# Two-block transformer kernel: the first stage with another order of loads, columns and rotation

## The edit

x is loaded by four tiles from SyncE's queue, with the identity ahead of it and the weights behind it. Its tiles are turned one by one during the first column group. The column groups come in the order qa, ka, qb, kb and vb, va, ga; all their banks are copied out by ScalarE. After the fourth group TensorE turns the rotated qa and ka; VectorE starts the rotation when the groups that it needs are there and the zero stores have been done. ScalarE issues the zero stores before its first copy. One of the barriers is gone, and the gate's Silu runs beside the scores.

```diff
-EVEN_WIDTHS = [512] * 5 + [256]
+EVEN_PARTS = [(OFF_QA, 512), (OFF_KA, 512), (OFF_QB, 512), (OFF_KB, 256), (OFF_VA, 512), (OFF_GA, 512)]
+TURNED = 3
 def pe_even(E):
-    pe.wait_ge(K.x_loaded, 16)
+    pe.wait_ge(K.ident_loaded, 16)
+    def turn_x(t):
+        pe.wait_ge(K.x_loaded[t], 16)
+        turned[t] = E.n
+        pe_transposes(E, tile_tasks(K.x, t))
+    turn_x(0)
+    for i, (_, width) in enumerate(EVEN_PARTS):
+        w = pe_weights(E).rearrange("p (k n) -> p k n", k=KD)
+        for t in range(T):
+            if i == 0:
+                if t + 1 < T:
+                    turn_x(t + 1)
+                E.wait_evacuated(turned[t], turned[t] + 2)
...
+            for k in range(KD):
+                mm = pe.matmul(E.bank(n)[:, 0:width], K.xT[:, k, P * t:P * t + P], w[:, k, 0:width], start=(k == 0), stop=(k == KD - 1))
...
+        if i == TURNED:
+            for j in range(2):
+                pe.wait_ge(K.rope_done, j + 1)
+                pe_transposes(E, tasks[RH * j:RH * j + RH])
     pe.wait_ge(K.consts_loaded, 16 * K.CONSTS)
-    n0 = E.n
-    pe_transposes(E, xt_tasks(K.x))
-    E.wait_evacuated(n0, E.n)
-    pe_linear(E, K.xT, EVEN_WIDTHS)
-    E.phase()
-    for i in range(2):
-        pe.wait_ge(K.rope_done, i + 1)
-        pe_transposes(E, tasks[RH * i:RH * i + RH])
     E.phase()
+def even_part_out(E, i, t):
+    off, width = EVEN_PARTS[i]
+    copy_out(E, [(E.K.even.h[:, t, off:off + width], lambda b: b[:, 0:width], "act")])
 def act_even(E):
-    copy_out(E, xt_out(K.xT))
     s.wait_ge(K.rows_zero, 1)
...
-    copy_out(E, linear_out(m.h, EVEN_WIDTHS))
-    E.wait_evacuated(n0, E.n)
-    s.wait_ge(K.rows_stored, 16)
-    s.wait_ge(K.rows_cleared, 16)
-    s.wait_ge(K.images_cleared, 16)
-    E.phase()
-    s.activation(m.ga, m.ga, ACT.Silu)
-    s.wait_ge(K.small_dve, 1)
...
+    copy_out(E, tile_out(K.xT, 0))
+    for i in range(len(EVEN_PARTS)):
+        for t in range(T):
+            if i == 0 and t + 1 < T:
+                copy_out(E, tile_out(K.xT, t + 1))
+            even_part_out(E, i, t)
+        if i == TURNED:
+            copy_out(E, rope_out(m)[0:2 * RH])
...
+        if i == TURNED + 1:
+            for h in range(RH):
+                s.wait_ge(K.decay_exponents, h + 1)
+                s.activation(m.G[:, h, :], m.G[:, h, :], ACT.Exp).then_inc(K.decays_ready, 1)
+    E.wait_evacuated(E.n - 8, E.n)
+    E.phase()
+    s.activation(m.ga, m.ga, ACT.Silu).then_inc(K.gate_ready, 1)
 def dve_even(E):
...
+    v.wait_ge(K.rows_stored, 16)
+    v.wait_ge(K.rows_cleared, 16)
+    v.wait_ge(K.images_cleared, 16)
     v.wait_ge(K.even_loaded, 16 * K.EVEN_DMAS)
...
+        for n in K.even_parts[i]:
+            v.wait_ge(K.bank_evacuated[n % 8], n // 8 + 1)
...
-    copy_out(E, rope_out(m)[0:2 * RH])
-    E.phase()
     for h in range(RH):
...
+    E.phase()
 def pool_even(E):
-    g.dma_start(K.x, d.x[0].rearrange("(t p) d -> p t d", p=P)).then_inc(K.x_loaded, 16)
     g.memset(m.zero, 0.0).then_inc(K.rows_zero, 1)
-    for dst, src in ((K.ident, d.c_ident), (K.ones, d.c_ones), ...
+    for dst, src in ((K.ones, d.c_ones), ...
 def sp_weights(E):
-        sp.wait_ge(K.phase_done, 4 * (5 + layer))
+        sp.wait_ge(K.phase_done, 4 * (4 + layer))
...
-    load_wide(d.w_in_even[0], 0, IN_EVEN)
+    sp.dma_start(K.ident, d.c_ident).then_inc(K.ident_loaded, 16)
+    for t in range(T):
+        sp.dma_start(K.x[:, t, :], d.x[0, P * t:P * t + P, :]).then_inc(K.x_loaded[t], 16)
+    for off, width in EVEN_PARTS:
+        load(d.w_in_even[0][:, off:off + width], KD)
```

More of the change, by code:

```diff
@@ L577, in pe_even @@
     K, m, pe = E.K, E.K.even, E.eng
-    pe.wait_ge(K.x_loaded, 16)
-    pe.wait_ge(K.consts_loaded, 16 * K.CONSTS)
-    n0 = E.n
-    pe_transposes(E, xt_tasks(K.x))
-    E.wait_evacuated(n0, E.n)
-    pe_linear(E, K.xT, EVEN_WIDTHS)
-    E.phase()
-    tasks = rope_tasks(m)
-    for i in range(2):
-        pe.wait_ge(K.rope_done, i + 1)
-        pe_transposes(E, tasks[RH * i:RH * i + RH])
+    pe.wait_ge(K.ident_loaded, 16)
+    tasks = rope_tasks(m)
+    turned = {}
+    def turn_x(t):
[3 more added lines that the diff above has]
+    turn_x(0)
+    K.even_parts = []
+    for i, (_, width) in enumerate(EVEN_PARTS):
+        w = pe_weights(E).rearrange("p (k n) -> p k n", k=KD)
+        K.even_parts.append([])
+        for t in range(T):
[3 more added lines that the diff above has]
+                E.wait_evacuated(turned[t], turned[t] + 2)
+            n = E.take()
+            K.even_parts[i].append(n)
+            E.wait_bank(n)
+            for k in range(KD):
+                mm = pe.matmul(E.bank(n)[:, 0:width], K.xT[:, k, P * t:P * t + P], w[:, k, 0:width], start=(k == 0), stop=(k == KD - 1))
+                if i and t == 0 and k == 0:
+                    mm.then_inc(K.w_used, 1)
+            E.filled(mm, n)
+        if i == TURNED:
+            for j in range(2):
+                pe.wait_ge(K.rope_done, j + 1)
+                pe_transposes(E, tasks[RH * j:RH * j + RH])
+    pe.drain().then_inc(K.w_used, 1)
+    pe.wait_ge(K.consts_loaded, 16 * K.CONSTS)
     E.phase()
@@ L670, in act_even @@
     s.dma_start(K.xs_dram.rearrange("(p r) d -> p r d", r=per), m.zero.unsqueeze(1).to_broadcast([P, per, D])).then_inc(K.rows_cleared, 16)
-    copy_out(E, linear_out(m.h, EVEN_WIDTHS))
-    E.wait_evacuated(n0, E.n)
-    s.wait_ge(K.rows_stored, 16)
-    s.wait_ge(K.rows_cleared, 16)
-    s.wait_ge(K.images_cleared, 16)
-    E.phase()
-    s.activation(m.ga, m.ga, ACT.Silu)
-    s.wait_ge(K.small_dve, 1)
-    s.activation(m.lg[:, 8:16], m.lg[:, 8:16], ACT.Exp, scale=-1.0).then_inc(K.small_act, 1)
-    s.wait_ge(K.small_dve, 2)
-    s.activation(m.lg[:, 24:32], m.lg[:, 16:24], ACT.Ln).then_inc(K.small_act, 1)
-    copy_out(E, rope_out(m)[0:2 * RH])
-    E.phase()
-    for h in range(RH):
-        s.wait_ge(K.decay_exponents, h + 1)
-        s.activation(m.G[:, h, :], m.G[:, h, :], ACT.Exp).then_inc(K.decays_ready, 1)
+    copy_out(E, tile_out(K.xT, 0))
[6 more added lines that the diff above has]
+            copy_out(E, rope_out(m)[0:2 * RH])
+            s.wait_ge(K.small_dve, 1)
+            s.activation(m.lg[:, 8:16], m.lg[:, 8:16], ACT.Exp, scale=-1.0).then_inc(K.small_act, 1)
+            s.wait_ge(K.small_dve, 2)
+            s.activation(m.lg[:, 24:32], m.lg[:, 16:24], ACT.Ln).then_inc(K.small_act, 1)
+        if i == TURNED + 1:
[3 more added lines that the diff above has]
+    E.wait_evacuated(E.n - 8, E.n)
+    E.phase()
+    s.activation(m.ga, m.ga, ACT.Silu).then_inc(K.gate_ready, 1)
     E.n += (T + 1) * RH
@@ L722, in dve_even @@
     v.scalar_tensor_tensor(e, lg, -1.0, lg, ALU.mult, ALU.max).then_inc(K.small_dve, 1)
[L723 to L726, removed]
+    for i, (x, heads, half, cos, sin) in enumerate(((m.h[:, :, OFF_QA:OFF_KA], RH, 64, m.cos128, m.sin128),
+                                                    (m.h[:, :, OFF_KA:OFF_VA], RH, 64, m.cos128, m.sin128),
+                                                    (m.h[:, :, OFF_QB:OFF_KB], WQ, 32, m.cos64, m.sin64),
+                                                    (m.h[:, :, OFF_KB:OFF_VB], WKV, 32, m.cos64, m.sin64))):
+        for n in K.even_parts[i]:
+            v.wait_ge(K.bank_evacuated[n % 8], n // 8 + 1)
         K.rope_count += 1
@@ L774, in dve_even @@
     E.link(ins)
+    v.wait_ge(K.gate_ready, 1)
     E.link(v.tensor_tensor(m.mix[:, :, 0:512], m.mix[:, :, 0:512], m.ga, ALU.mult))
@@ L1442, in pool_even @@
     K, m, g, d = E.K, E.K.even, E.eng, E.K.d
-    g.dma_start(K.x, d.x[0].rearrange("(t p) d -> p t d", p=P)).then_inc(K.x_loaded, 16)
     g.memset(m.zero, 0.0).then_inc(K.rows_zero, 1)
-    for dst, src in ((K.ident, d.c_ident), (K.ones, d.c_ones), (K.before, d.c_before), (K.upto, d.c_upto), (K.since, d.c_since)):
+    for dst, src in ((K.ones, d.c_ones), (K.before, d.c_before), (K.upto, d.c_upto), (K.since, d.c_since)):
         g.dma_start(dst, src).then_inc(K.consts_loaded, 16)
@@ L1455, in pool_even @@
     load_gains(E, d.ln1_gain[0:1, :], d.ln1_bias[0:1, :])
-    for _ in range(3):
+    for _ in range(2):
         E.phase()
@@ L2627, in bass_two_block_kernel @@
     K.d, K.out, K.rope_count = d, out, 0
-    K.CONSTS, K.EVEN_DMAS, K.MOE_DMAS, K.GD_DMAS = 5, 9, (7, 11), 2 + GCT
+    K.CONSTS, K.EVEN_DMAS, K.MOE_DMAS, K.GD_DMAS = 4, 9, (7, 11), 2 + GCT
     K.phases = dict(pe=0, act=0, dve=0, pool=0)
@@ L2680, in bass_two_block_kernel @@
         K.more_used = sem("more_used")
-        K.x_loaded = sem("x_loaded")
+        K.x_loaded = [sem(f"x_loaded_{t}") for t in range(T)]
+        K.ident_loaded = sem("ident_loaded")
+        K.gate_ready = sem("gate_ready")
         K.consts_loaded = sem("consts_loaded")
@@ L2752, in bass_two_block_kernel @@
             K.beyond.append(V)
-        n = KD + T * len(EVEN_WIDTHS) + 2 * RH
+        n = KD + T * len(EVEN_PARTS) + 2 * RH
         K.ret_scores = {}
```

## What the kernel has to compute

```python
h = x @ w_in                       # 1024 -> 2816
qa, ka, va, ga, qb, kb, vb = jnp.split(h, EVEN_SPLITS, axis=-1)   # 512 512 512 512 512 128 128
qa = rope(qa.reshape(B, S, RET_HEADS, RET_HEAD_DIM), pos)
ka = rope(ka.reshape(B, S, RET_HEADS, RET_HEAD_DIM), pos) * (RET_HEAD_DIM ** -0.5)
ya = bidirectional_retention(qa, ka, va, decay_logit)     # scores q.k times gamma^|i-j|, then times v
...
ya = jax.nn.silu(ga) * ya.astype(x.dtype)
qb = rope(qb.reshape(B, S, WIN_Q_HEADS, WIN_HEAD_DIM), pos) * (WIN_HEAD_DIM ** -0.5)
kb = rope(kb.reshape(B, S, WIN_KV_HEADS, WIN_HEAD_DIM), pos)
yb = window_attention_with_sink(qb, kb, vb, sink_logit)
return jnp.concatenate([ya, yb], axis=-1) @ w_out
# then layer norm, a mixture of 32 experts, a Fourier layer with its experts, and a second block
```

## Where the time went without the edit

| | before |
|---|---|
| median of 3 runs | 3223.11 us (3207.8 to 3226.42) |
| the profiled execution | 3221.63 us, span 3219.8 us |
| PE busy | 2612.0 us (81%) |
| DVE busy | 886.5 us (28%) |
| ACT busy | 380.2 us (12%) |
| chain that ended last, by engine | PE 61%, DMA 22%, DVE 11%, issue 3% |
| DMA, first slice of 80.5 us | 368 GB/s, 9 tenths busy |

### One profiled run, no edit

How to read it: one execution, slowest core, us unless ns; L and a number is a source line. 1 busy time by engine, 2 the same in 40 slices (tenths; PEclk the granted TensorE clock), 3 DMA queues, 4 the chain that set the end, 5 groups by cost and what they waited for, 6 DMA issues and landing times.

```text
span 3219.8 us, 25700 instructions
## 1 busy us (share of the span) xinstructions
PE 2612.0 (81%) x9900; PEld 1368.6 (43%) x9900; DVE 886.5 (28%) x2048; ACT 380.2 (12%) x759; POOL 144.9 (5%) x258
## 2 busy tenths in 40 slices
PE   7966957877858587777827897775998999999998
PEld 3445522322214332222213654435886456444443
DVE  0066421111115511111152514355443303211003
ACT  0014010000000110000000412021111001100000
POOL 1000010000010100000011000103210000000000
PEclk9987979989889798989968985697877999999999
DMA  9310179999990589999945020001212231122220
GB/s 368 142 53 3 58 311 428 428 428 428 428 381 31 199 351 429 428 428 428 429 177 117 9 75 0 15 0 45 56 34 105 83 114 53 52 79 78 79 78 26
DMA packets 135253, 599.75 MB, mean 186 GB/s; under 512 B 27003, under 2 KB 49642, under 8 KB 110463
## 3 DMA queue, kind: packets, MB, share of 16 engines
q1 hardware_dynamic: 108832, 503.10, 39.1%
q10 hardware_dynamic: 14703, 55.84, 4.4%
q0 software_dynamic: 11632, 39.62, 3.9%
HBM read 542.13 MB, written 56.40 MB: 186 GB/s over the span
## 4 chain that ended last, share of the span: by engine, by line
PE 61%; DMA 22%; DVE 11%; issue 3%; POOL 1%; ACT 1%; SPq 0%; PEldq 0%; ACTq 0%; POOLq 0%; DVEq 0%; PEld 0%
PE products L209 15%; PE products L2367 10%; DMA arena<-in_expert_w_down_dram 9%; DMA ring<-in_expert_w_up_dram 9%; PE products L937 6%; PE products L2463 6%; PE products L956 4%; PE products L161 3%; PE products L1856 2%; PE products L426 2%; PE products L409 1%; PE products L1925 1%; PE products L1670 1%; PE products L1946 1%; PE products L1657 1%
## 5 line engine op out<-in xcount | busy, mean ns | idle before, releaser
L209 PE MATMUL products<-ring,xT 128*128 128x512 f32 (+4 forms) x1344 | 528.7, 556 | 34.9 <-DVEq L135 19.8
L209 PEld LDWEIGHTS products<-ring,xT 128*128 128x128 f32 x1344 | 251.9, 197 | 309.1 <-issue 277.7
L937 PE MATMUL products<-arena 128*64 128x512 f32 x992 | 281.4, 714 | 94.4 <-issue 89.2
L937 PE MATMUL products<-ring,arena 128*64 128x512 f32 x1056 | 258.5, 632 | 58.0 <-DMA ring<-in_expert_w_up_dram 32.1
L2367 PE MATMUL products<-xT,ring 128*128 128x512 f32 x640 | 282.1, 602 | 3.8 <-issue 2.1
L1302 DVE TENSOR_TENSOR arena<-arena,products 64x512 f32<-64x512 f32 x64 | 66.5, 1040 | 648.6 <-ACT arena L1136 648.6
L956 PE MATMUL products<-ring,arena 128*64 128x512 f32 x480 | 215.1, 601 | 35.5 <-DMA arena<-in_expert_w_down_dram 35.5
L956 PE MATMUL products<-arena 128*64 128x512 f32 x544 | 229.5, 600 | 2.4 <-ACT arena L1147 2.4
L161 PE MATMUL products<-ident,arena 128*128 128x128 f32 (+2 forms) x660 | 103.3, 323 | 155.2 <-DVEq L1386 69.9
L2463 PE MATMUL products<-ring,arena 128*128 128x512 f32 x512 | 221.8, 594 | 2.9 <-DVE arena L2489 2.3
L937 PEld LDWEIGHTS products<-arena 128*64 128x64 f32 x992 | 93.8, 163 | 253.0 <-issue 253.0
(11 more groups left out here) (386 smaller groups left out, 2526.3 us busy)
## 6 DMA issues: line engine op xcount, KB each, us to landing
ring<-in_expert_w_gate_dram SPq DMA_DIRECT2D x34, 2048.0 KB, 18.7
arena<-in_expert_w_down_dram SPq DMA_DIRECT2D x34, 2048.0 KB, 23.7
ring<-in_expert_w_up_dram SPq DMA_DIRECT2D x32, 2048.0 KB, 23.3
arena<-in_expert_w_up_dram SPq DMA_DIRECT2D x32, 2048.0 KB, 18.9
arena<-in_expert_w_gate_dram SPq DMA_DIRECT2D x30, 2048.0 KB, 13.8
ring<-in_expert_w_down_dram SPq DMA_DIRECT2D x30, 2048.0 KB, 19.4
ring<-in_w_ff_dram SPq DMA_DIRECT2D x16, 2048.0 KB, 8.5
arena<-slot_rows ACTq DMA_DIRECT2D x32, 512.0 KB, 10.2
```

Source lines behind the costliest of these rows:

```text
L209: mm = E.eng.matmul(E.bank(n)[:, 0:width], xT[:, k, P * t:P * t + P], w[:, k, 0:width], start=(k == 0), stop=(k == KD - 1))
L937: out.append(E.eng.matmul(bank[SB * i:SB * i + SB, :], m.xsT[:, k, SB * u:SB * u + SB], w[:, k, :], start=(k == 0), stop=(k == KD - 1)))
```

## Timing with the edit

About level: a run takes 0.41% less time than it did.

The kernel after takes 3205.89 us (median of 20 runs, 3194.75 to 3219.98), the kernel before, timed with it, 3219.39 us (20 runs, 3207.8 to 3230.67). The ratio is 0.9959, 95% interval 0.9947 to 0.9972: 13.5 us less, a small but clear gain.

What follows compares the result with a forecast made beforehand. The prediction took TensorE to set the time where the change acts: 26 us from hidden rotation plus 2.4 from warm first scores minus 8 for a later start gave 20 us less, 3203 us, range 3184 to 3219.

Steps and rivals of the forecast that it cites:

- the rotation under the projection: Between projection and first score: rotation fits under later column groups, first product to scores 159 us instead of 185, 26 less.
- scores at the full clock: At the first scores after the projection: they run warm, which saves 2.4 us.
- 8 lost at the start: Before the projection: zero stores issued first fall on loads of x, weights and constants; first product near 33 us, 8 later.
- term for a barrier: Between projection and scores: one barrier stays on TensorE, estimated at 1.5 us.
- the shared engines: At the start: x, first weights, expert_rows and constants at 368 GB/s take 30 us from about 3.
- ScalarE held by its issue: At the start: ScalarE, which evacuates x tile 0, issues the clears first; issuing slot_rows had held its queue for 21.68 us.
- The other start that the forecast named: At the first product: if ScalarE is not held and w0 lands early, it comes near 15 us, time near 3185 us.
- The stores did not hold up the rotation: At the rotation, which waits for the clears: they should end near 90 us, while the turns are due near 134.
- 33 + 3.5 x 27.5 + 2: Turns due near 134 us: first product near 33, 27.5 per column group of 512, turning last x tiles adds 2.

## Looking back

### Why the prediction was right, and which of its terms were mis-sized

The forecast was 3203 us, 20 less than before, as a sum of 26 us from the rotation under the projection, 2.4 from scores at the full clock, and 8 lost at the start. Measured were 3205.89 us, 13.5 less than before. That the two times lie 2.9 us apart is in part luck: the forecast counted from a median of three runs, 3223.11 us, where twenty give 3219.39. The change itself was put 6.5 us too high.

**The cause of the gain is the overlap: right.** Before, TensorE waited from the end of the projection (176.35 us) to the first score (210.02) for rotation, decays and two barriers. After, first product to scores takes 158.3 us instead of 185.1; 159 was forecast. Its term for a barrier, 1.5 us, came from no row; end of projection to scores took 0.8 us. With the old start of the loads put back and the rest of the change kept, the kernel took 3187.13 us (ratio to before 0.9897, 0.9858 to 0.9936), more gain than the whole change brings (0.9959, 0.9947 to 0.9972).

**The zero stores, moved ahead, delay the start: right, but 12 us and not 8.** This is the term that was mis-sized. The forecast took the weights to be there once x, the first weights, the first zero store (expert_rows) and the constants, about 11 MB, had moved, and put the first product at 33 us; it came at 36.7. The first weights landed at 34.9 us, when the engines had moved some 12.4 MB (the rates of the first six slices of 5.75 us, added up): expert_rows had landed at 31.9 us, and the store behind it was under way. And one more x tile is turned between the weights and the first product, 1.97 us that the sum left out. With the stores issued late and reading their zeros from elsewhere, the first product came at 26.4 us and the kernel took 3194.6. The forecast named two causes, the shared engines and ScalarE held by its issue. Only the first one set the start: with the x copies moved to VectorE, the first of them ran 27.7 us earlier, and TensorE went on 0.4 us earlier.

**How the queues share.** The DMA view of the kernel after, by queue (packets, MB, share of the engines), q1 being SyncE's loads, q10 ScalarE's stores and q0 GpSimd's constants. From 15 to 20 us:

```profile
q0 software_dynamic: 186, 0.83, 42.3%
q10 hardware_dynamic: 190, 0.78, 37.8%
q1 hardware_dynamic: 198, 0.41, 22.6%
```

From 30 to 34 us, when the constants had landed:

```profile
q10 hardware_dynamic: 285, 1.11, 67.4%
q1 hardware_dynamic: 285, 0.56, 36.1%
```

The queues get the same number of packets, but a packet of the weights carries 2 KB (0.56 MB in 285) and one of the stores 4 KB. So the weights got half the bytes of the stores beside them, and a third of all in the second stretch, a fifth in the first. The Trainium skill says, in "DMA: Bandwidth & Descriptors", section "Queues, rings and completion order", that each DMA engine round-robins between the queues that have work. The trace agrees, with 285 packets of each queue. What it costs: identity, x and first weights (4160 KB) landed at 308 KB/us with no other queue at work, 176 beside the constants, and 122 beside constants and zero stores. Ahead in issue order is not ahead in time where another queue is full.

**The other start that the forecast named, near 15 us, needed more than it said.** It was to come, with a time near 3185 us, if ScalarE is not held and the weights land early. With the stores out of the way the first product still came at 26.4 us; with the constants held too, until the first weights had landed, it came at 16.2 and the kernel took 3181.84 us. So the price was right and the way there took a second edit.

**The stores did not hold up the rotation: right.** They landed near 90 us (forecast 90), the turns were due at 135.9 (forecast 134, though its own terms, 33 + 3.5 x 27.5 + 2, come to 131). Issued late with the shared source the stores landed 29 us later, at 119.7, TensorE waited 7.9 us, and the time went to 3201.5 us.

**Scores at the full clock: 3.0 us instead of 2.4.** The granted clock was 0.50 over the first scores before (210 to 214 us) and is 1.00 over them now (195 to 203); the first 16 with the wait behind them took 9.85 us and take 7.14. So the first stage and the retention together gained 26.8 + 3.0 - 12.0 = 17.8 us, where 20 were forecast.

**What the sum left out is the granted clock of the stages behind.** It took them to be unchanged. In the profiled executions the window attention, the next stage, took 67.5 us at a granted clock of 0.83 before and 76.0 us at 0.73 after: 8.5 us of the 17.8 were lost there, 2.4 us came back later, and 11.7 us remain between the spans. The matmuls and VectorE's work of that stage are the same, and a table load that ScalarE now has there ends 4 us before its result is needed. The kernel with the x copies on VectorE entered the stage 1 us apart, with that load too, and went through it in 61.7 us at 0.92. Added products in the gap ahead of it (TensorE at work while VectorE normalizes) gave 3193.84 us and 62.4 us for the stage. So the clock takes those microseconds, and not the work.

Nor need they be lost in the median. The kernel with the stores late and their own source took 75.95 us in the same stage, at 0.71; its lead on the kernel before was 28.4 us ahead of it, 19.9 behind it and 29.0 at the end, and its median is 27.9 us lower. How much of the 4.3 us between 17.8 and 13.5 is the clock stays open, as there is one profile per kernel. The twenty runs of the kernel after fit it: the fastest, 3194.75 us, had the highest mean granted clock, 0.889, and the slowest, 3219.98, the lowest, 0.879. The Trainium skill, "TensorE: Matmul & The Clock Gate", section "What's actually happening", has a gate that passes all or half of the clock by how busy TensorE has been, and calls it run-variable how many matmuls run before it opens. The trace agrees with the two levels: 0.50 and 1.00 in the windows, that is 1.2 and 2.4 GHz. That it varies between runs fits the spread of the twenty; no two profiles of one kernel show it.

### What to carry to other kernels

Work hidden under a busy TensorE was worth nearly its full length here (26.8 of 33.7 us). But the loads that let TensorE begin should have the DMA engines to themselves: hold back stores and constants that nobody needs yet, on whatever queue they are, until the first weights have landed (16.2 us against 36.7 here). Where queues must share, look at bytes per packet: at equal turns the 2 KB rows of the weights got half of what the 4 KB rows of the stores got. Ask of each early store also who overwrites its source, since moving it late moves that writer too. And after a gap, expect a matmul stage to move by several microseconds with the granted clock alone (61.7 to 76.0 us here for the same matmuls), so judge a change of this size by medians, and its mechanism by the stage's own rows.

### What the hardware showed unexpectedly

- The issue of one large store holds its engine: slot_rows (12.8 MB) kept ScalarE for 21.68 us before and 28.72 us after, each time about until expert_rows, the first of the three stores, had landed (at 48.1 us, the issue over at 47.2, before; at 31.9 and 32.6 after). The issue of three weight loads, 8.86 us before, took 27.99 us beside the full queues, 17.61 us without the zero stores, and 7.29 us with the constants out of the way too (x stands ahead of the weights in that queue only after).
- The granted clock reads 1.00 in the first 10 us, when TensorE is idle or has just begun, yet eight turns took 1.94 us there and 0.87 us at 44.83 us. The rate of the instructions tells what the clock column of an idle stretch does not.
- Queues that were full at the same time got the same number of packets: 285 and 285 in 4 us for stores of 4 KB and weights of 2 KB, 1.11 MB against 0.56; before the change 368 and 368 from 30 to 36 us, 1.51 MB against 0.75.
- Products that nobody reads, 22 of 128x512 in an idle gap, left the kernel 12 us faster (medians 3205.89 and 3193.84; ratios to before 0.9959, 0.9947 to 0.9972, and 0.9916, 0.9889 to 0.9944).
